# Two pairs of buffers for h's parts, and the last gate of each FFN in side-by-side halves

**Profile.** How to read it: one execution, slowest core, us unless ns; L and a number is a source line. 1 busy time by engine, 2 the same in 40 slices (tenths; PEclk the granted TensorE clock), 3 DMA queues, 4 the chain that set the end, 5 groups by cost and what they waited for, 6 DMA issues and landing times.

```text
span 958.5 us, 15322 instructions
## 1 busy us (share of the span) xinstructions
PE 947.2 (99%) x5418; PEld 817.6 (85%) x5418; DVE 853.7 (89%) x1119; ACT 633.1 (66%) x771; POOL 26.7 (3%) x55
## 2 busy tenths in 40 slices
PE   9999999999999999999999999999999999999996
PEld 9978888888788988888998888898888889888885
DVE  6999998966899999998999999988578989999986
ACT  6666665568884667675566767655688765667653
POOL 0000000001101000000000000000010100000000
PEclk9999999999999999999999999999999999999999
DMA  8576645672344565555636484654633445555554
GB/s 318 209 264 229 253 175 178 217 263 89 132 154 159 217 211 212 185 212 185 220 132 220 176 306 175 219 177 177 220 143 119 171 159 202 221 176 220 175 188 154
DMA packets 34653, 187.28 MB, mean 195 GB/s; under 512 B 3888, under 2 KB 3888, under 8 KB 19504
## 3 DMA queue, kind: packets, MB, share of 16 engines
q1 hardware_dynamic: 33120, 177.22, 51.4%
q0 software_dynamic: 1488, 9.45, 2.5%
HBM read 185.61 MB, written 1.05 MB: 195 GB/s over the span
## 4 chain that ended last, share of the span: by engine, by line
PE 91%; DVE 6%; issue 1%; DMA 1%; ACT 0%; DVEq 0%; POOL 0%; SPq 0%; ACTq 0%; POOLq 0%
PE bank L1599 67%; PE bank L1455 8%; PE bank L1457 8%; PE bank L1456 8%; PE bank L1518 1%; DVE w_lo L952 1%; DVE w_lo L909 1%; DMA raw<-stream 1%; DVE stick_t L931 1%; PE bank L1830 1%; DVE h_lo L1143 0%; DVE w_lo L959 0%; DVE stick_t L938 0%; DVE stick_t L941 0%; DVE w_lo L918 0%
## 5 line engine op out<-in xcount | busy, mean ns | idle before, releaser
L1599 PE MATMUL bank<-xT,w_hi 128*128 128x512 f32 (+1 forms) x1248 | 397.2, 387 | 0.0
L1599 PEld LDWEIGHTS bank<-xT,w_lo 128*128 128x128 f32 x1200 | 223.2, 188 | 49.7
L1599 PE MATMUL bank<-xT,w_lo 128*128 128x256 f32 x1200 | 234.6, 278 | 0.0
L510 ACT ACTIVATE w_hi<-raw 128x2048 fp32r<-128x2048 f32 x116 | 221.8, 1912 | 2.0 <-DMA raw<-stream 1.9
L1599 PEld LDWEIGHTS bank<-xT,w_hi 128*128 128x128 f32 x1248 | 198.0, 189 | 6.0 <-issue 0.9
L909 DVE TENSOR_TENSOR w_lo<-raw,w_hi 128x2048 fp32r<-128x2048 f32 x54 | 123.5, 2287 | 10.2 <-ACT w_hi L510 10.0
L651 ACT ACTIVATE ez<-bank 128x512 f32<-128x512 f32 x64 | 38.5, 601 | 104.0 <-PE bank L1599 104.0
L1599 PE MATMUL bank<-w_hi,h_hi 128*128 128x512 f32 x252 | 98.6, 391 | 2.3 <-DVE h_lo L1143 2.3
L1599 PE MATMUL bank<-w_lo,h_hi 128*128 128x512 f32 x252 | 98.6, 391 | 0.0
L1599 PE MATMUL bank<-w_hi,h_lo 128*128 128x512 f32 x252 | 98.4, 391 | 0.0
L1455 PE MATMUL bank<-xT,w_hi 128*128 128x256 f32 x304 | 86.2, 284 | 0.0
(11 more groups left out here) (189 smaller groups left out, 1577.7 us busy)
## 6 DMA issues: line engine op xcount, KB each, us to landing
raw<-stream SPq DMA_DIRECT2D x110, 1024.0 KB, 4.8
raw<-stream SPq DMA_DIRECT2D x110, 512.0 KB, 4.5
lnp<-ln_gb POOLq DMA_DIRECT2D x6, 1024.0 KB, 5.1
band<-rel_band POOLq DMA_DIRECT2D x2, 1024.0 KB, 9.8
xn<-x POOLq DMA_DIRECT2D x1, 1024.0 KB, 6.7
out<-xn SPq DMA_DIRECT2D x4, 256.0 KB, 2.0
qT<-first SPq DMA_DIRECT2D x2, 384.0 KB, 4.1
kT<-first SPq DMA_DIRECT2D x2, 384.0 KB, 5.1
```

The costliest lines, as they stand in the source:

```text
L510: nc.scalar.activation(w_hi[:, at(slot if into is None else into)], raw[:, slot, :], ACT.Copy).then_inc(hi_ready, 1)
L1599: return nc.tensor.matmul(o, w, x, start=start, stop=stop, skip_group_check=True)
```

**Starting point.**

| | before |
|---|---|
| median of 3 runs (lowest to highest) | 958.84 us (958.73 to 960.05) |
| the profiled execution: time; span of its trace | 960.52 us; 958.5 us |
| TensorE (PE) busy; VectorE (DVE); ScalarE (ACT) | 947.2 us (99%); 853.7 us (89%); 633.1 us (66%) |
| share of the chain that ended last: PE; DVE; issue; DMA | 91%; 6%; 1%; 1% |
| granted TensorE clock, mean | 0.998 of full speed |

**Computes.**

```python
def swiglu(x, w_gate, w_up, w_down):
    return (jax.nn.silu(x @ w_gate) * (x @ w_up)) @ w_down

for l in range(DEPTH):                                   # DEPTH = 2
    x = layer_norm(ALPHA * x + 0.5 * swiglu(x, ffn1_w_gate[l], ffn1_w_up[l], ffn1_w_down[l]), ...)
    ...                                                  # attention, layer norm
    x = layer_norm(ALPHA * x + 0.5 * swiglu(x, ffn2_w_gate[l], ffn2_w_up[l], ffn2_w_down[l]), ...)
```

**Patch.** h's high and low parts get a second pair of buffers, in the memory of sp_hi and sp_lo that only attention used; stages take the two pairs in turn, so the loop now has two stages in a pass. ScalarE rounds h as soon as its sums are there, ahead of the gate's first copy, and VectorE takes h's low part between the two halves of the up weights. The last gate of each FFN is done in the wide form, its first half ahead of what is left of the down product before it (rest) and its second half behind; so its two sides are copied by ScalarE, added by VectorE (gate_sum) and then go through SiLU. VectorE's order behind it changes with that: the split of the last up unit ahead of two sums, the last gated product ahead of the first half of the next weights' split, and h's last low part ahead of their second half.

```diff
--- before.py
+++ after.py
@@ -154,6 +154,9 @@
 
         sp_hi = sb("sp_hi", [P, 2, 512], F32R)
         sp_lo = sb("sp_lo", [P, 2, 512], F32R)
+
+        H_HI, H_LO = ((h, flat(s)[:, 0:7 * P].rearrange("p (i t) -> p i t", i=7))
+                      for h, s in ((h_hi, sp_hi), (h_lo, sp_lo)))
 
         SP_HI = [flat(h_hi)[:, 0:512], flat(hl_hi), sp_hi[:, 0, :], sp_hi[:, 1, :]]
         SP_LO = [flat(h_lo)[:, 0:512], flat(hl_lo), sp_lo[:, 0, :], sp_lo[:, 1, :]]
@@ -320,7 +323,7 @@
 
         def wide_gate(l, f, j):
 
-            return (2 * l + f) * (SF - 2) + (j - 2)
+            return (2 * l + f) * (SF - 1) + (j - 2)
 
         def wide(l, f, j):
 
@@ -589,9 +592,9 @@
                     gate = slice(0, 256) if f else slice(256, 512)
                     nc.scalar.activation(sg[:, c], bank[4 + tb][:, gate], ACT.Silu).then_inc(done, 1)
 
-                def high_h(j):
+                def high_h(j, k):
                     act.wait_ge(hsum_done, seven_step(l, f, j) + 1)
-                    nc.scalar.activation(h_hi[:, :, :], hs[:, 1:8, :], ACT.Copy).then_inc(hhi_done, 1)
+                    nc.scalar.activation(H_HI[k][:, :, :], hs[:, 1:8, :], ACT.Copy).then_inc(hhi_done, 1)
 
                 def first_unit_hi():
                     act.wait_ge(raw_ready[1], loaded(l, 1, first[1] + 1))
@@ -609,7 +612,7 @@
                         act.wait_ge((half_ready, raw_ready[0])[half], 16)
                         nc.scalar.activation(w_hi[:, at(0, c)], raw[:, 0, c],
                                              ACT.Copy).then_inc((first_hi, hi_ready)[half], 1)
-                    high_h(0)
+                    high_h(0, 0)
                     first_unit_hi()
                     split_differences_hi(l, f, 0)
                     silu(1, 2)
@@ -665,16 +668,16 @@
                 def up_hi(j):
                     split_hi(l, base + 3 * j, 0, first[0] + j)
 
-                def last_of_h_and_parts(j):
+                def last_parts(j):
                     act.wait_ge(unit_used, used(l, base + 3 * j + 1))
-                    high_h(j)
                     split_last_parts_hi(l, f, j)
 
-                def step(j, more=True):
+                def step(j, k, more=True):
                     up_hi(j + 1)
+                    high_h(j, k)
+                    copy_gate(j, 0)
                     differences(j)
-                    copy_gate(j, 0)
-                    last_of_h_and_parts(j)
+                    last_parts(j)
                     copy_gate(j, 1)
                     next_gate(j)
                     silu_sums(j)
@@ -685,27 +688,31 @@
 
                 act.sem_inc(up_copied, 2)
                 next_pure(1)
+                high_h(1, 1)
                 differences(1)
                 up_hi(2)
-                last_of_h_and_parts(1)
+                last_parts(1)
                 act.wait_ge(hf_done, it(l, f, 1) + 1)
                 silu(2, 5)
                 next_gate(1)
                 copy_up(2, 0)
                 next_pure(2)
                 copy_up(2, 1)
-                with act.Fori(2, SF - 1) as j:
-                    step(j)
-                step(SF - 1, more=False)
+                with act.Fori(1, (SF - 1) // 2) as i:
+                    for k in range(2):
+                        step(2 * i + k, k)
+                step(SF - 1, 0, more=False)
                 split_hi(l, base + 3 * SF + 3, 0, first[0] + 1 + SF)
+                copy_gate(SF, 0)
 
                 act.wait_ge(unit_used, used(l, base + 3 * SF + 1))
                 act.wait_ge(hf_done, it(l, f, SF) + 1)
                 nc.scalar.activation(h_hi[:, 0:4, :].rearrange("p (c b) t -> p c b t", c=2), h_pair,
                                      ACT.Copy).then_inc(hhi_done, 1)
                 split_hi(l, base + 3 * SF + 4, 1, first[1] + 1 + SF)
-                silu(FP - 1, 3 * SF + 2)
+                copy_gate(SF, 1)
                 split_hi(l, base + 3 * SF + 5, 2, first[2] + 1 + SF)
+                silu_sums(SF)
                 if r < 3 * DEPTH - 2:
                     act.wait_ge(half_ready, loaded(l, 0, first[0] + FP))
                     act.wait_ge(unit_used, used(l, base + 3 * SF + 1))
@@ -1080,6 +1087,7 @@
 
                 if part == 0:
                     dve.wait_ge(xn_done, phase(l, 2 * f) * 4 + 4)
+                    dve.wait_ge(lo_part, 2 * seven_step(l, f, SF - 1) + 2)
                     dve.wait_ge(m_done, n * 4 + 1)
                     nc.vector.tensor_copy(both, M[1][:, :]).then_inc(m_read, 1)
                     add(1, 1, M[1][:, :], first=True)
@@ -1138,9 +1146,9 @@
                     dve.wait_ge(hsum_step, n + 2)
                     nc.vector.tensor_tensor(hs[:, 5, :], hs[:, 7, :], hs[:, 3, :], ALU.subtract).then_inc(hsum_done, 1)
 
-                def low_h(j):
+                def low_h(j, k):
                     dve.wait_ge(hhi_done, it(l, f, j) + 1)
-                    nc.vector.tensor_tensor(h_lo[:, :, :], hs[:, 1:8, :], h_hi[:, :, :].bitcast(F32),
+                    nc.vector.tensor_tensor(H_LO[k][:, :, :], hs[:, 1:8, :], H_HI[k][:, :, :].bitcast(F32),
                                             ALU.subtract).then_inc(hlo_done, 1)
 
                 def gated_rows(r, tb):
@@ -1163,7 +1171,7 @@
                         split_half_lo(half)
                     weight_sums(l, f, 0, FILLED[base + 1] + 1)
                     split_pure_lo(l, f, 0)
-                    low_h(0)
+                    low_h(0, 0)
                     split_differences_lo(l, f, 0)
                 else:
                     if f:
@@ -1192,13 +1200,13 @@
                     h_sums(j + 1)
                     split_pure_lo(l, f, j + 1)
                     if r < 0:
-                        low_h(j + 1)
+                        low_h(j + 1, 1)
                         split_up_lo(l, base + 3 * j + 6, 0)
                         split_up_lo(l, base + 3 * j + 6, 1)
                         split_differences_lo(l, f, j + 1)
                     else:
                         split_differences_lo(l, f, j + 1)
-                        low_h(j + 1)
+                        low_h(j + 1, 1)
                         split_up_lo(l, base + 3 * j + 6, 0)
                         split_up_lo(l, base + 3 * j + 6, 1)
 
@@ -1208,11 +1216,11 @@
                     nc.vector.tensor_tensor(gate_sums[:, :, 0:T], gate_sums[:, :, 0:T], gate_sums[:, :, T:2 * T],
                                             ALU.add).then_inc(gate_summed, 1)
 
-                def low_parts(j):
+                def low_parts(j, k):
                     split_up_lo(l, base + 3 * j + 3, 0)
+                    low_h(j, k)
+                    split_up_lo(l, base + 3 * j + 3, 1)
                     split_differences_lo(l, f, j)
-                    split_up_lo(l, base + 3 * j + 3, 1)
-                    low_h(j)
                     split_last_parts_lo(l, base + 3 * j + 4)
                     gate_sum(j)
 
@@ -1226,42 +1234,43 @@
 
                 split_last_parts_lo(l, base + 7)
                 next_unit(1)
-                with dve.Fori(2, SF - 1) as j:
-                    low_parts(j)
-                    next_unit(j)
-
-                low_parts(SF - 1)
+                with dve.Fori(1, (SF - 1) // 2) as i:
+                    for k in range(2):
+                        low_parts(2 * i + k, k)
+                        next_unit(2 * i + k)
+
+                low_parts(SF - 1, 0)
                 split_lo(l, base + 3 * SF + 2, 2)
                 gather(l, f, 0)
                 up_sum(SF, 0)
                 gather(l, f, 1)
                 up_sum(SF, 1)
+                split_lo(l, base + 3 * SF + 3, 0)
                 gather(l, f, 2)
-                split_lo(l, base + 3 * SF + 3, 0)
 
                 dve.wait_ge(hhi_done, it(l, f, SF) + 1)
                 nc.vector.tensor_tensor(h_lo[:, 0:4, :].rearrange("p (c b) t -> p c b t", c=2), h_pair,
                                         h_hi[:, 0:4, :].bitcast(F32).rearrange("p (c b) t -> p c b t", c=2),
                                         ALU.subtract).then_inc(hlo_done, 1)
                 gather(l, f, 3)
+                gate_sum(SF)
                 split_lo(l, base + 3 * SF + 4, 1)
                 split_lo(l, base + 3 * SF + 5, 2)
                 last = 2 * l + f == 2 * DEPTH - 1
+                gated(FP - 1, 3 * SF + 3, M[1])
                 if not last:
                     dve.wait_ge(next_first_hi, 2 * l + f + 1)
                     c = at(3, HALVES[0])
                     nc.vector.tensor_tensor(w_lo[:, c], raw[:, 0, HALVES[0]], w_hi[:, c].bitcast(F32), ALU.subtract)
-                gated(FP - 1, 3 * SF + 3, M[1])
+                dve.wait_ge(hhi_done, it(l, f, FP - 1) + 1)
+                nc.vector.tensor_tensor(hl_lo[:, :, :].rearrange("p c (b t) -> p c b t", b=2), h_pair,
+                                        hl_hi[:, :, :].bitcast(F32).rearrange("p c (b t) -> p c b t", b=2),
+                                        ALU.subtract).then_inc(hlo_done, 1)
```

(60 more changed lines are left out.)

**Predicted.** TensorE was taken to bound the kernel where the change acts, its loop matmuls running without a gap. The terms -0.2 - 0.1 + 3 x 0.3 gave +0.6 us: 959.4 us, range 957.0 to 961.6.

**Outcome.** About level: a run takes 0.24% more time than it did.

| | before | after |
|---|---|---|
| median (lowest to highest), measured together | 959.12 us (958.62 to 960.74, 16 runs) | 961.58 us (960.78 to 963.13, 16 runs) |
| span of the trace | 958.5 us | 959.9 us |
| TensorE (PE) busy; VectorE (DVE); ScalarE (ACT) | 947.2; 853.7; 633.1 us | 947.1; 853.7; 636.7 us |
| granted TensorE clock, mean | 0.998 | 0.999 |

The ratio is 1.0024, 95% interval 1.0017 to 1.0031: 0.24% slower. Measured again later, it was 1.0027 (last experiments).

The account below looks back on a forecast made before the run.

Parts of the forecast that it names:

- "same": Whole kernel: time neither faster nor slower, chance 0.58, beside 0.19 for faster and 0.23 for slower.
- The mechanism at the layer norm: After three FFNs, VectorE's extra sum makes the layer norm at least 0.4 us later, past the transpose's 0.33 us slack.
- the net cost at three FFN ends: Ends of the three FFNs with a stage behind them: a loss of 0.1 to 0.5 us each, 0.3 taken.
- the waits for h's low part: Two steps, 2.3 us of TensorE waits: expected to move to the gate's first copy, giving back nearly nothing, 0.1 us won.
- The gate's own gain: Last gate of each FFN: 5.56 us instead of 5.76, saving TensorE 0.2 us each, 0.8 us over four.
- The strongest way to a slower end: Before last down products: VectorE's queue holds back h's last low part, all four FFNs wait about 1 us, 962.5 us.

Follow-up runs that it names:

- last experiments: The changed kernel, unaltered, measured again on another chip against the kernel before: 962.06 us against 959.3, ratio 1.0027.

**Why the prediction had the main mechanism and not its size.**

The prediction said 959.4 us, 0.6 us more than the 958.84 us of the kernel before, in a range of 957.0 to 961.6, with "same" as the likeliest case (0.58). The kernel took 961.58 us against 959.12, 2.46 us or 0.24% slower: four times the loss in the sum. That this lies inside the range, by 0.02 us, is luck; measured again the kernel took 962.06 us. The mechanism at the layer norm was right, but two terms of the sum were too small: the net cost at three FFN ends (0.9 us in all; it was about 1.7) and the waits for h's low part (0.1 us won; 0.83 us were lost).

**The main cause.** The wide form of the last gate saves TensorE 0.2 us in each FFN, but its two sides must be copied and added, and that sum and its waits fall on VectorE at the FFN's end, where VectorE has a queue of splits to work off before it can start the layer norm. Three times in the kernel TensorE then stands before a transpose until the first normalised half is there. Each stand cost TensorE 0.76 to 0.83 us against the kernel before, 2.35 us in all, for 0.85 us won by four gates. That is 1.5 of the 2.33 us lost by the traces; the other 0.83 us went in the first two stages of the first FFN (below). With the last gate, and the orders behind it, put back as before these waits were gone and the kernel took 959.5 us (959.0 for the kernel before on that chip). With the wide gate kept, but 2.3 us of VectorE's work ahead of the layer norm left out, they were gone too, and the kernel took 958.81 us. So it is VectorE's lateness that TensorE waits for; how much of it is the new sum's and how much the new order's, no run separates.

**The gate's own gain (-0.8 us over four FFNs) was right.** The gate takes 5.56 us for 5.76, 0.85 us less over four FFNs.

**The net cost at the three FFN ends (0.1 to 0.5 us each, 0.3 taken) was mis-sized.** It was 0.55 to 0.62 each: 0.76 to 0.83 lost, 0.21 won. The step reckoned with one more sum of 0.69 us and 0.26 us of idle time to swallow it, and so with a layer norm "at least 0.4 us later". VectorE's second sum of the layer norm came 0.76 us later: of the 1.44 us from 180.44 to 181.88, 0.68 us is the lateness with which the changed kernel reached the last gate. Against TensorE, which the cheaper gate had brought forward, it was 0.95 us (TensorE's last product ahead of the transpose moved from 184.70 to 185.19 only). VectorE's timeline shows why, first in the kernel before:

```profile
161.15 0.69 DVE L1077 SCALAR_TENSOR_TENSOR xn<-xn,bank 128x512 f32<-128x512 f32 x1 [1.49 <-PE bank L1599]
...
171.39 2.29 DVE L909 TENSOR_TENSOR w_lo<-raw,w_hi 128x2048 fp32r<-128x2048 f32 x1 [0.62 <-ACT w_hi L510]
```

and in the changed kernel:

```profile
161.83 0.69 DVE L1084 SCALAR_TENSOR_TENSOR xn<-xn,bank 128x512 f32<-128x512 f32 x1 [1.48 <-PE bank L1608]
...
164.03 2.29 DVE L916 TENSOR_TENSOR w_lo<-raw,w_hi 128x2048 fp32r<-128x2048 f32 x1 [0.72 <-ACT w_hi L513]
...
170.07 0.69 DVE L1216 TENSOR_TENSOR soft_t<-soft_t 128x512 f32<-128x512 f32 x1
...
178.99 2.36 DVE L978 TENSOR_TENSOR w_lo<-raw,w_hi 128x1024 fp32r<-128x1024 f32 x2 [0.15 <-ACT w_hi L533]
```

Behind the first of these lines the kernel before had two holes, 0.62 us at 171.39 and 0.26 us ahead of the second sum. The new order fills both, and opens one of 0.72 us ahead of the split at 164.03, which the change took ahead of two sums although ScalarE had not yet made its high part, and one of 0.15 us at 178.99. The holes closed and the holes opened nearly cancel (0.88 and 0.87 us), so nothing was left to take up the new sum of 0.69 us at 170.07, and the slack of 0.33 us before the transpose was gone.

The second half of the mis-sizing is how a wait is read. The trace of the changed kernel gives the first transpose 0.55 us of idle time, but counts it from the modelled end of the matmul ahead (0.39 us after its start), while without a wait the next one starts 0.24 us after that start. From start to start the transpose came 0.94 us after its forerunner (185.19 to 186.13), 0.24 before the change: 0.70 lost. And the matmul behind the transposes started 0.41 us after them (186.13 to 186.54), 0.35 before: together 0.76. The Trainium skill, Perfetto Trace Analysis, section Tensor Engine Instruction, says that the profiler estimates a matmul's end and does not observe it; this trace agrees, with matmuls of 0.39 us that follow each other every 0.23.

**The waits for h's low part (2.3 us, "move to the copy and give back nearly nothing") were half right.** One of the two waits was the late load of a single execution. The other, 1.35 us in stage 2 of the first FFN, did move to the gate's copy. But there the change lost 0.83 us where the sum had 0.1 won. The prediction looked at the order of ScalarE in stage 2 and not at stage 1, where the change puts h's rounding ahead of the high part of the next up unit. In the first FFN h's sums come late, ScalarE's queue stood 2.93 us for them, and the up unit behind it came 1.1 us late to VectorE, in a stretch where VectorE had no idle time in the kernel before: TensorE's wait for the gate's copy was 1.72 us. With the rounding put behind the up unit in stage 1, ScalarE began that unit at 34.47 us and not at 37.24, VectorE's hole closed, the wait was 1.12 us, and the kernel took about 1.0 us less (960.1 us, ratio 1.0014 after 1.0024). The Trainium skill, Perfetto Trace Analysis, section Tensor Engine Instruction, calls ScalarE's and VectorE's execution queues strictly first in, first out; the idle 2.93 us with a ready unit of weights behind it agrees.

**What the buffers in turn are worth was not foreseen.** With the last gate and stage 1's order both put back, the rest of the change took 957.75 us, 0.13% under the kernel before (interval 0.04 to 0.22%). The loop of two stages alone gave nothing measurable (959.18 against 959.3 us on another chip). The traces show 0.24 us of the gain, in stage 2 of the first FFN, and the shortest executions on that chip differ by 0.18 us only (957.61 against 957.79). The rest stays open. It may lie in executions with late loads: the kernel before spread over 2.3 us on that chip in 33 runs, the variant over 1.0 in 11. The traces do not bear that out: a late load cost the kernel before 1.2 us in one execution, but one also cost the changed kernel, with its two pairs of buffers, 1.7 us.

**The strongest way to a slower end** in the prediction was the gate's longer way to its SiLU holding back h's last low part in all four FFNs, for 962.5 us. The time came near that, the mechanism was another: the list of TensorE's waits in the changed kernel has none for h's last low part; it waited one step later, for the layer norm.

**What to carry to other kernels.**

Before a piece of work is made cheaper on the engine that sets the pace, add up what it puts on the others in the stage behind it, up to the next point where the pacing engine must wait; 0.2 us won and 0.76 lost at the same place is what a queue with little idle time (0.88 us here, lost again to two new holes) does. An instruction moved ahead in an in-order queue must be checked at the stage where its input comes latest (here the first), since all that stands behind it waits too. And read a wait of TensorE from start to start: the idle time in the record left out a quarter of its cost here.

**What was not expected of the hardware.**

Busy shares tell nothing here: TensorE was 99% busy in both traces, 947.2 and 947.1 us, with 2.5 us between the times. The Trainium skill, Perfetto Trace Analysis, section Identifying the Most-Contended Engine, says that matmul busy share is not a good measure of how close a kernel is to roofline. What these numbers show is narrower: kernels that differ by 2.5 us are equal in it.

One stage of the loop in the first FFN, in which TensorE never waits, took 15.91 us in the four traces from one chip and 15.92 to 15.95 us in the two from another, about 0.15% (0.026 us) apart, at a mean granted clock of 0.997 to 0.999 in all of them. This is not the chip's doing alone: in the one trace of the kernel before the same stage takes 15.91 us in some passes and 15.93 in others. The cause stays open. Over the 24 such passes of four FFNs a step of 0.026 us would come to about 0.6 us, which is of the size of some differences here.
